# Delta rule as 64-token chunks, with inverses in 32x32 blocks and a transition matrix per chunk

**Profile.** How to read it: one execution, slowest core, us unless ns; L and a number is a source line. 1 busy time by engine, 2 the same in 40 slices (tenths; PEclk the granted TensorE clock), 3 DMA queues, 4 the chain that set the end, 5 groups by cost and what they waited for, 6 DMA issues and landing times. The chain is left out here.

```text
span 704.3 us, 11511 instructions; the slowest of 8 cores (688.6 to 704.3 us)
## 1 busy us (share of the span) xinstructions
PE 648.2 (92%) x4770; PEld 611.2 (87%) x4770; DVE 313.7 (45%) x695; ACT 184.5 (26%) x339; POOL 176.2 (25%) x135
## 2 busy tenths in 40 slices
PE   2999999999889997899999999997799999999994
PEld 1896899999889976899999989984489889999994
DVE  3862364743844026756755755742543061110113
ACT  4543431231431152332333233223230030000002
POOL 0610773211233236623522531003700000000000
PEclk9999758999969999999999999999755899999998
DMA  8560241211231305411220000004700799999700
GB/s 219 154 176 5 77 102 51 60 31 31 60 90 33 114 22 154 93 45 55 87 74 14 13 1 13 2 1 113 263 1 0 196 306 301 306 301 301 294 1 30
DMA packets 61324, 73.78 MB, mean 105 GB/s; under 512 B 5155, under 2 KB 51888, under 8 KB 61269
## 3 DMA queue, kind: packets, MB, share of 16 engines
q1 hardware_dynamic: 58651, 68.27, 32.4%
q0 software_dynamic: 2320, 4.29, 2.6%
q10 hardware_dynamic: 302, 0.49, 0.2%
HBM read 71.78 MB, written 1.33 MB: 104 GB/s over the span
## 5 line engine op out<-in xcount | busy, mean ns | idle before, releaser
L1349 DVE COPY_PREDICATED df_tt<-c_levels,dl_ps 128x384 f32<-128x384 int32 x96 | 56.4, 589 | 72.6 <-PE dl_ps L1472 67.8
L813 PE MATMUL pc_main<-h_hi,in_whi 128*128 128x342 f32 (+1 forms) x320 | 85.5, 341 | 3.4 <-DVE full L995 3.4
L813 PE MATMUL pc_main<-h_lo,in_whi 128*128 128x342 f32 (+1 forms) x320 | 83.9, 336 | 0.0
L813 PE MATMUL pc_main<-h_hi,in_wlo 128*128 128x342 f32 (+1 forms) x320 | 83.8, 335 | 0.0
L674 POOL TENSOR_TENSOR in_wlo<-in_raw,in_whi 128x1024 fp32r<-128x1024 f32 x21 | 49.8, 2375 | 134.2 <-ACT in_whi L826 134.1
L1461 PE MATMUL dl_ps<-df_tt,dl_lt 128*128 128x128 f32 x576 | 73.4, 282 | 8.7 <-DVE df_tt L1340 6.5
L1461 PEld LDWEIGHTS dl_ps<-df_tt,dl_lt 128*128 128x128 f32 x576 | 68.1, 194 | 13.3 <-DVE df_tt L1340 7.6
L2105 PE MATMUL mf_ps<-mf_h,st_raw 128*128 128x129 f32 x672 | 76.7, 274 | 0.0
L2105 PEld LDWEIGHTS mf_ps<-mf_h,st_raw 128*128 128x128 f32 x672 | 75.8, 191 | 0.0
L1220 ACT ACTIVATE dl_x<-dl_ps 128x384 f32<-128x384 f32 x96 | 47.2, 492 | 102.0 <-PE dl_ps L1461 102.0
L813 PEld LDWEIGHTS pc_main<-h_hi,in_whi 128*128 128x128 f32 x320 | 65.0, 220 | 4.1 <-issue 3.7
(11 more groups left out here) (414 smaller groups left out, 970.9 us busy)
## 6 DMA issues: line engine op xcount, KB each, us to landing
in_raw<-in_w_in SPq DMA_DIRECT2D x22, 512.0 KB, 3.7
st_raw<-in_w_gate SPq DMA_DIRECT2D x11, 1024.0 KB, 14.2
st_raw<-in_w_up SPq DMA_DIRECT2D x11, 1024.0 KB, 16.2
st_raw<-in_w_down SPq DMA_DIRECT2D x11, 1024.0 KB, 14.9
d_rows<-delta_rows SPq DMA_DIRECT2D x8, 768.0 KB, 6.2
ld_x<-in_x_rows SPq DMA_DIRECT2D x8, 512.0 KB, 6.2
st_raw<-in_w_out SPq DMA_DIRECT2D x4, 1024.0 KB, 8.6
bias<-c_rows SPq DMA_DIRECT2D x6, 512.0 KB, 7.0
```

The source lines that it names most:

```text
L813: last = pe.matmul(main[s % 2][:, g, 0:width], a[s % len(a)][:, k], c[:, k, cols], start=(k == 0 and n == 0), stop=(k == KD - 1 and n == 2))
L1349: dve.copy_predicated(tt[c % 3][:, 1 if lv == LEVELS else 0, part_of(part)], chosen(MASK[lv]), of_slot(s, part)).then_inc(t_added[s], 1)
```

**Timings so far.**

| what | us |
|---|---|
| time, median of 3 runs (lowest to highest) | 702.52 (702.37 to 704.49) |
| the profiled execution, its own time | 706.13 |
| span of its slowest core, which the profile shows | 704.3 |
| spans of the eight cores | 688.6 to 704.3 |
| PE (TensorE) busy | 648.2, 92% of the span |
| DVE (VectorE) busy | 313.7 |
| ACT (ScalarE) busy | 184.5 |
| POOL (GpSimd) busy | 176.2 |

**Reference program.**

```python
def gated_delta_rule(q, k, v, g, beta, s0):
    C = DELTA_CHUNK                      # 64
    ...
    gcum = jnp.cumsum(gc, axis=-1)
    decay = jnp.exp(jnp.where(causal, gcum[..., :, None] - gcum[..., None, :], -jnp.inf))
    kb = kc * bc[..., None]
    lower = jnp.where(strict, jnp.einsum('nbhid,nbhjd->nbhij', kb, kc) * decay, 0.0)
    tmat = lax.linalg.triangular_solve(lower + eye, ..., lower=True, unit_diagonal=True)
    u = tmat @ (vc * bc[..., None])
    w = tmat @ (kb * jnp.exp(gcum)[..., None])
    qk = jnp.where(causal, jnp.einsum('nbhid,nbhjd->nbhij', qc, kc) * decay, 0.0)
    def step(S, xs):
        v_new = u_i - w_i @ S
        o_i = (q_i * jnp.exp(g_i)[..., None]) @ S + qk_i @ v_new
        S = S * jnp.exp(g_last) + (k_i * jnp.exp(g_last - g_i)).T @ v_new
        return S, o_i
```

**Change tried.** The delta rule now works in 16 chunks of 64 tokens, two to a 128-token tile; the 96 lower matrices have 32x32 blocks on the diagonal (48 tiles of four blocks, one on each group of 32 partitions) and one 32x32 block under it. All diagonal blocks are inverted first, in four levels of doubling, in two units of 24 tiles over two banks each; one more pair of products makes the block between them. Each chunk then gives a matrix `turn_m` and an addend `add_n`, so that the state goes through a chunk by one product and one addition. The decay factors are made by GpSimd and ScalarE in slots 18 to 21 of the projection; the sums for the gates move from slots 16 and 17 to slots 9 and 11. GpSimd gathers the key pages at the start of the delta rule and the six bias loads are issued there at once.

In the tables and the projection (`NMAT` is 48, `SUB` is 32):

```diff
-    m.levels = put("levels", [P, 8, P])
-    m.keep = put("keep", [P, P])
+    m.halves = put("halves", [P, 4, P])
+    m.blocks = put("blocks", [P, 3, P])
...
+def load_block_rows(eng, m, of_group, to, signal):
+
+    for g in range(4):
+        line = m.rows_dram[of_group(g)].rearrange("n t -> (n t)").unsqueeze(0)
+        eng.dma_start(to[g * SUB:(g + 1) * SUB].rearrange("p n t -> p (n t)"),
+                      line.to_broadcast([SUB, NMAT * SUB])).then_inc(signal, 16)
...
+                    if s == 15:
+                        wait_emptied(sp, number["c_rows",])
+                        sp.dma_start(m.rows_dram.rearrange("g n t -> n g t"), cum_rows[:, 1].rearrange(
+                            "n (g t) -> n g t", t=SUB)).then_inc(m.rows_stored, 16)
+                        sp.dma_start(m.c_dram[:], cum_rows[:, 0]).then_inc(m.c_stored, 16)
+                    if s == 17:
+
+                        wait_emptied(sp, number["sums", 5])
+                        sp.wait_ge(m.rows_stored, 16)
+                        load_block_rows(sp, m, lambda g: g, m.diag_decay, m.diag_in)
+                        load_own_rows(sp, m, m.own_rows, m.own_rows_in)
+                    if s == 20:
+
+                        wait_emptied(sp, number[("spread",) + spreads[-1]])
+                        sp.wait_ge(b_stored, 16 * 2)
+                        load_block_rows(sp, m, lambda g: g // 2 * 2 + 1, m.off_decay, m.off_in)
...
+                def diag_differences():
+
+                    pool.wait_ge(cums_copied, 3)
+                    pool.wait_ge(m.diag_in, 64)
+                    pool.tensor_tensor(diag, diag, over_block(m.cums), ALU.subtract).then_inc(decay_diff, 1)
+                    pool.wait_ge(decay_diff, 1)
+                    keep = m.blocks[:, 0, KEEP * SUB:(KEEP + 1) * SUB]
+                    pool.tensor_tensor(diag, diag, keep.unsqueeze(1).broadcast_to([P, NMAT, SUB]), ALU.add).then_inc(decay_diff, 1)
+
+                def off_differences():
+
+                    pool.wait_ge(m.off_in, 64)
+                    pool.tensor_tensor(off, off, over_block(m.first_cums), ALU.subtract).then_inc(decay_diff, 1)
+
+                def weigh_decay(n):
+
+                    pool.wait_ge(decay_exp, n + 1)
+                    part = (diag, off)[n]
+                    pool.tensor_tensor(part, part, over_block(m.less_beta), ALU.mult).then_inc(decay_done, 1)
+                    pool.wait_ge(decay_done, 2 * n + 1)
+                    for e in range(2):
+                        first = e * NMAT // 2 + PAIRS * (NC - 1)
+                        last = pool.tensor_copy(m.own_decay[:, n, e], part[:, first:first + PAIRS])
+                    last.then_inc(decay_done, 1)
...
+                    if s == 18:
+                        diag_differences()
+                    if s == 19:
+                        weigh_decay(0)
+                        off_differences()
+                    if s == N - 1:
+                        weigh_decay(1)
...
+                        act.activation(m.diag_decay[:], m.diag_decay[:], ACT.Exp).then_inc(decay_exp, 1)
...
+                        act.activation(m.off_decay[:], m.off_decay[:], ACT.Exp).then_inc(decay_exp, 1)
```

In the delta rule, whose old functions, all go (added lines only):

```diff
+        blocks_of = lambda t, v: t[:].rearrange("p (e s n) t -> p s e n t", e=2, s=2)[:, v]
+        lines_of = lambda t, v: t[:].rearrange("p (e s n) t -> p s e (n t)", e=2, s=2)[:, v]
+        sums_of = lambda b, v: ps[:, b + 2 * v:b + 2 * v + 2, 0:W]
+        block_sums_of = lambda b, v: sums_of(b, v).rearrange("p e (n t) -> p e n t", t=SUB)
+        bank_of = lambda u: 2 * (u % 2) + u // 2
+        block = lambda n, count=1: m.blocks[:].rearrange("p l t -> p (l t)")[:, n * SUB:(n + count) * SUB]
...
+                    pool.wait_ge(t_added, nth(LEVELS + 1, v))
+                    which = block(ON_BLOCK, 2).rearrange("p (a t) -> p a t", t=SUB).unsqueeze(1).broadcast_to([P, 12, 2, SUB])
+                    for u in (v, v + 2):
+                        last = pool.tensor_tensor(whole[:, 12 * u:12 * u + 12].rearrange("p n (a t) -> p n a t", t=SUB),
+                                                  inv[:, 12 * u:12 * u + 12].unsqueeze(2).broadcast_to([P, 12, 2, SUB]), which,
+                                                  ALU.mult)
+                    last.then_inc(whole_done, 1)
...
+                def copy_y(c):
+                    act.wait_ge(y_done, c + 1)
+                    act.copy(y[c % 2][:].rearrange("p h d -> p (h d)"), ps[:, 6, 0:DW]).then_inc(y_copied, 1)
+
+                def copy_n(c):
+                    for r in range(2):
+                        act.wait_ge(m_done, 2 * c + r + 1)
+                        act.copy(add_n[c % 2][:, r].rearrange("p i d -> p (i d)"),
+                                 ps[:, 2 * (c % 2) + r, DW // 2:DW]).then_inc(n_done, 1)
...
+                        act.copy(lines_of(x, v), sums_of(0, v)).then_inc(x_copied, 1)
...
+                def first_lower(v):
+
+                    dve.wait_ge(gram_done, v + 1)
+                    dve.tensor_tensor(lines_of(lt, v), sums_of(0, v), lines_of(lt, v), ALU.mult).then_inc(lt_done, 1)
+
+                def first_turned(v):
+
+                    dve.wait_ge(lt_done, v + 1)
+                    dve.wait_ge(started, v + 1)
+                    dve.copy_predicated(blocks_of(inv_t, v), over_pair(0), blocks_of(lt, v)).then_inc(masked, 1)
+
+                def turn_first(v):
+
+                    dve.wait_ge(masked, v + 1)
+                    dve.transpose(lines_of(inv, v), lines_of(inv_t, v)).then_inc(t_added, 1)
...
+                def add_level(lv, v):
+
+                    dve.wait_ge(z_done, nth(lv, v))
+                    dve.copy_predicated(blocks_of(inv, v), over_pair(lv), block_sums_of(4, v)).then_inc(t_added, 1)
+
+                def turn_level(lv, v):
+
+                    dve.wait_ge(t_added, nth(lv + 1, v))
+                    dve.transpose(lines_of(inv_t, v), lines_of(inv, v)).then_inc(t_turned, 1)
+
+                def scale_rows(c):
+
+                    dve.wait_ge(rows_done, c + 1)
+                    dve.tensor_tensor(by_row(kd[c % 2]), turned(4), weights(m.beta_late[:], c), ALU.mult).then_inc(kd_done, 1)
+                    dve.tensor_tensor(by_row(ke[c % 2]), turned(4), weights(m.exps[:, 0], c), ALU.mult).then_inc(ke_done, 1)
+
+                def take_m(c):
+
+                    dve.wait_ge(mn_done, c + 1)
+                    dve.wait_ge(spread_done, c + 1)
+                    for r in range(2):
+                        dve.tensor_tensor(turn_m[c % 2][:, r].rearrange("p i d -> p (i d)"),
+                                          spread[c % 2][:, r].rearrange("p i d -> p (i d)"),
+                                          ps[:, 2 * (c % 2) + r, 0:DW // 2], ALU.subtract).then_inc(m_done, 1)
+
+                def next_state(n):
+
+                    dve.wait_ge(s_done, n)
+                    dve.wait_ge(n_done, n + 1)
+                    to = m.state if n == CHUNKS - 1 else states[(n + 1) % 4]
+                    dve.tensor_tensor(to[:].rearrange("p i d -> p (i d)"), ps[:, 7, 0:DW // 2],
+                                      add_n[n // 2 % 2][:, n % 2].rearrange("p i d -> p (i d)"), ALU.add).then_inc(s_added, 1)
...
+                for c in range(NC):
+                    if c < LAST:
+                        scale_rows(c + 1)
+                    if c >= 2:
+                        next_state(2 * c - 2)
+                    take_m(c)
+                    if c >= 1:
+                        next_state(2 * c - 1)
...
+                def gram(second):
+
+                    for c in range(4):
+                        for i in range(PAIRS):
+                            for g in range(4):
+                                for e in range(2):
+                                    first = (4 * second + c) * P + g * SUB
+                                    keys = m.full[half(e), T_KB + i, first:first + SUB]
+                                    n = c * PAIRS + i
+                                    last = pe.matmul(ps[group(g), 2 * second + e, n * SUB:(n + 1) * SUB], keys, keys, start=True,
+                                                     stop=True)
+                    last.then_inc(gram_done, 1)
+
+                def off_gram(second):
+
+                    for c in range(4):
+                        for i in range(PAIRS):
+                            for r in range(2):
+                                for e in range(2):
+                                    first = (4 * second + c) * P + r * HD
+                                    n = c * PAIRS + i
+                                    last = pe.matmul(ps[group(2 * r), 4 + 2 * second + e, n * SUB:(n + 1) * SUB],
+                                                     m.full[half(e), T_KB + i, first:first + SUB],
+                                                     m.full[half(e), T_KB + i, first + SUB:first + HD], start=True, stop=True)
+                    last.then_inc(off_gram_done, 1)
+
```

(181 more changed lines are left out.)

640 lines of the change are left out of this document (218 added, 422 removed).

**Predicted.** TensorE was taken to bound the delta rule: small products 111 us, 64x64 ones 32, transposes 11 and waits 11 make 165 us, 59 less. With 2 us given back in the projection, the forecast was 645 us, range 604 to 692.

**Outcome.** New time over old: 0.9155, so faster.

| | before | after |
|---|---|---|
| time, median (lowest to highest), 10 runs each | 702.45 (696.04 to 729.79) us | 642.89 (636.67 to 648.41) us |
| ratio, 95% interval | | 0.9155, 0.9108 to 0.9201 |
| profiled execution: own time, span of its slowest core | 706.13, 704.3 us | 641.17, 639.3 us |
| spans of the eight cores | 688.6 to 704.3 us | 624.5 to 639.3 us |

The account below looks back on a forecast made before the run.

Parts of the forecast that it names:

- What bounds the stage: Delta rule: TensorE is the limit, so the number of products and a small one's cost count; stage 165 us, 59 less.
- VectorE's passes hide behind the products: Delta rule levels: VectorE's work of about 4.6 us a level hides against 21 us of products.
- The price of a small product: Delta rule: 2016 products of 32x32 at 55 ns, two instructions each, take 111 us.
- The Gram products: Start of the delta rule: 192 + 96 products, counted among the 2016 small ones at 0.055 us each.
- The rest of the stage: Delta rule besides small products: 64x64 products 32 us, 48 transposes 11 us, waits 11 us.
- The term of 73 ns a 64x64 product: Delta rule: about 440 products of 64x64, two instructions of about 36 ns each, take 32 us.
- The way to slower: Delta rule: small products keep TensorE's clock low, stage about 308 us, kernel near 786; slower by over 0.3% had 0.12.
- The feared half clock: Delta rule: TensorE's granted clock stays low, 0.50 as in attention, so 143 us of products become 286.
- the rival: The way to slower: delta rule products at half the clock, kernel near 786 us; slower by over 0.3% had 0.12.
- with overlap the stage would be under 130 us: Delta rule: products on separate groups of 32 rows and columns may overlap, and then the stage is under 130 us.
- What was given back: Projection: 2 us lost to seven more GpSimd passes of 1.8 to 3.6 us each, mostly hidden; none lost elsewhere.

**Why the prediction came true, and where its steps missed.**

**What bounds the stage.** The prediction had TensorE as the limit, with the time going by the number of products and the price of a small one. That is right as to what to count, and it is the main cause of the measured outcome: the delta rule went from 224.2 to 160.1 us on the profiled cores. From the first to the last product of the stage, the mean of the eight cores went from 224.0 to 156.7 us, 67 us less. TensorE needed about 232 ns for each of its 910 products before. Now the 2016 products of 32x32 take 121.3 us with all their waits, 60 ns each, and the 38.8 us after them hold everything else. What makes them that short is that neighbours in the program lie on different groups of 32 rows and columns: without that, the four levels of doubling took 54 us more. No run has the inversion in small blocks without the matrices per chunk, so how the gain divides between the two is open. VectorE's passes hide behind the products, as was said: 15.8 us of the 86.2 us of the levels.

**The price of a small product.** It was put at 55 ns, two instructions of 27, from starts of 64x64 products in attention. The levels came out at 56 ns a product, 86.2 us for the 84.5 that this price gives. That the two agree is luck, as the picture behind the price was another: small products one after the other, at a pace of TensorE that was read at a granted clock of 1.00. Here, at a clock of 0.50, TensorE does an instruction in 13.3 ns and then pauses: 256 instructions (128 matmuls and 128 weight loads) come in about 3.6 us, whatever they hold. With products twice as wide, a burst took 1.94 us and its pause 1.52 at a clock of 1.00, and 3.53 and 0.20 us at 0.50; the time from burst to burst stayed, and so did the kernel's time (ratio to the kernel before 0.9158, against 0.9155). In the levels the queue for code moved 24 packets of 16 KB, one for each burst, and each burst starts 1.2 to 1.6 us after its packet has landed. With the other transfers moved away from the Gram products these took 14.8 us for 24.0; with 3 MB of loads moved beside the products of the block between, those took 17.2 for 11.1. So the wait is for code that comes by DMA. The Trainium skill, "Runtime: NRT & Kernel Launch", section "Instruction fetch mechanics", says that code is refilled in blocks of 16 KiB, 256 instructions, by the sequencer's own DMA queue; the bursts and the packets here agree. It also holds that this fetch is hidden, since dispatch is slower than the refill; here the measurement decides, with 1.93 us of work to 1.5 us of pause.

**The Gram products.** At 55 ns, 288 of them were to take 16 us; they took 24.0, and 20.2 to 25.1 on the eight cores. Here the small products were priced too low. The change issues six bias loads and eight gathers of key pages at the very start, and the code waits behind them (DMA share 0.63): its packets start 6.7 and 7.6 us after each other. Taking the loads away removed the 8 us there, but the block between, beside which they then ran, took 6.5 us more on the mean of the cores and the rest of the stage 3 us more, so that the kernel's ratio was 0.9142 against 0.9155, no gain that can be told.

**The rest of the stage.** 64x64 products, transposes and waits were put at 32 + 11 + 11 = 54 us; the stretch after the block between took 38.8 us. By the distances between starts in the trace of the slowest core, the 64x64 products took about 21 us and not 32, the transposes 7 and not 11, and the waits 10. The term of 73 ns a 64x64 product was too high: at a clock of 1.00, the 192 of them that use all four quarters of the array in turn start 30 ns apart (24 products in 0.71 us), and those that use two quarters about 60 ns. A transpose is one instruction, 120 ns from the next at that clock, where 230 ns had been taken. This surplus of 15 us hid the 10 us missing in the small products.

**The way to slower.** The feared half clock came: the granted clock was 0.50 from the start of the stage to 391 us, and 1.00 in the states. The kernel did not go to 786 us, mainly because four products on four groups of 32 rows and columns overlap. Their order showed it: with the products of one group following each other the levels took 140.1 us instead of 86.2 and the kernel 701.67 us, where the kernel before had a median of 710.80 on that chip. Even then an instruction took 45.6 ns at the half clock, where the rival had counted twice 27. The prediction named the overlap only as what spoke against this rival; it is worth 54 us. It also said that with overlap the stage would be under 130 us. The overlap came, but the supply of code held the stage at 160: of the 60 us in which TensorE was idle there, 53.6 were waits at "issue" among the small products. The Trainium skill, "TensorE: Matmul & The Clock Gate", Part 3 on packing small matmuls, says that matmuls on different 32x32 tiles of the array run concurrently; the 13.3 ns against 45.6 ns of these traces agree.

**What was given back.** 2 us were allowed for the projection. On the slowest cores the delta rule began at 258.4 and 258.8 us, but the mean of the eight cores went from 253.3 to 260.2, 7 us later. Part of that is the start of the stage, which waits for all engines. TensorE stood idle there for 1.4 us before and for 4.0 us now, on the mean of the cores, as GpSimd's last passes over the new decay factors end after TensorE's last product of the projection (at 255.15 us):

```profile
253.42 2.78 POOL L723 TENSOR_TENSOR off_decay<-off_decay,c_less_beta 128x1536 f32<-128x1536 f32 x1 [3.35 <-ACT off_decay L997]
256.26 0.47 POOL L727 COPY c_own_decay<-off_decay 128x96 f32<-128x96 f32 x2
...
258.84 1.92 PE L1468 MATMUL dl_ps<-full 64*32 64x32 f32 x166 [3.68 <-PEq L109]
```

So this work was not all hidden: 2.6 us of the 7 are here. The mean clock of the eight cores from 180 to 225 us was 0.86 after and 0.90 before, which is by estimate 0.04 x 45 = 1.8 us more; where the rest comes from was not tried. Attention and the feed-forward part kept their time (65.5 and 64.3 us, 156.2 and 156.1 us on the profiled cores).

So 645 us was forecast for 642.89. The limit was named rightly, TensorE and the number of its products; what paces a small product was not, and that the number came so close is luck in part, as terms cancelled: 10 us too few for the small products, 5 too few for the projection, 15 too many for the rest of the stage.

**What to carry to other kernels.**

Small matmuls are cheap only where neighbours in the program lie on different groups of 32 rows and columns: look at the loop order first, for it was worth 54 us here. Then count instructions and not columns alone: where matmuls with their weight loads would follow each other faster than every 27 ns or so, code supply was the limit here. A profile shows it as pauses at "issue" every 128 matmuls, with one packet of code for each, and large loads issued at the same time lengthen them. At that point a lower clock and wider products cost little (at half clock, 64 columns still fit, with 3.53 us of work in a period of 3.73), and what is left is to need fewer instructions, which no run here tried.

**What the runs showed of the hardware.**

- 256 instructions of TensorE need 3.3 to 4.0 us to arrive where other transfers are few, in the changed kernel's levels (1.93 us of work and 1.4 to 2.1 us of pause); beside the bias loads and gathers their packets started 6.7 and 7.6 us apart.
- Within a burst of the levels a matmul instruction takes 13.3 to 13.6 ns on four alternating groups, at a granted clock of 0.50 with 32 columns as at 1.00 with 64; it takes 25.4 ns at 0.50 with 64 columns, and 45.6 ns at 0.50 with 32 on one group.
- With TensorE busy for all of 140.1 and 153.4 us, by 32x32 products of 32 columns alone or with a full product after every twelve, its granted clock stayed at 0.50. With 64 columns, and pauses, it was 1.00 for most of the levels on every core.
- A full 128x128 product among small ones costs 0.65 us at a clock of 0.50.
